# Second MoE layer: four short token lists in one unit on four 32-column strips, and each set's down product behind its own up product

## What was changed

An L set becomes one unit of four experts on four strips of 32 columns. Every set is now exactly one unit, so partial-row forms of the helpers go, and the inner turn, the silu, the product and the copies always take 128 rows. On TensorE the down product of set n comes behind the up product of set n itself, with the turns of set n+1 and the sum of set n-1 in between. The two halves of the rows' turn get a bank each (0 and 1), and the down halves are worked in the order 1, 0.

```diff
         if kind == 'L':
             n = LIGHT // 4
-            sets.append((FULL[1] + MIDDLE // 2 + j, [((r + 2 * n * g, r + 2 * n * g + n), [(64 * g, 64 * g + 32), (64 * g + 32, 64 * g + 64)])
-                                                     for g in range(2)]))
+            sets.append((FULL[1] + MIDDLE // 2 + j, [(tuple(r + n * q for q in range(4)), [(32 * q, 32 * q + 32) for q in range(4)])]))
...
+HALVES = (1, 0)
...
                 if latent(l):
                     turn_stream()
+                    pe.wait_ge(m_sem(l, 'xg_loaded0'), 16)
                     for half in range(2):
-                        turn_of_set(0, half, 0)
-                    for u in range(n_units + 1):
-                        if u < n_units:
...
-                            set_up(n % 2, STRIPS[u], [expert_views(expert_slot(l, first_load[u] + m))[0] for m in range(len(units[u]))])
-                        turns = u + 1 < n_units and begins(u + 1)
-                        if u == 0:
+                        set_turn(0, half)
+                    for n in range(N_SETS):
+                        up_of_set(n)
+                        if n == 0:
                             start_sum()
-                        if turns:
-                            turn_of_set(SET_OF[u + 1], 0, u)
-                        if u == 2:
-                            pe.wait_ge(m_sem(l, 'hhT_done'), 2)
-                            lists_rest(bank[0])
-                        for n in range(N_SETS):
-                            if LAST_UNIT[n] == u - 2:
-                                accumulate(n)
-                        if u >= 1:
-                            down_of_unit(u - 1, 0)
-                        if turns:
-                            turn_of_set(SET_OF[u + 1], 1, u)
-                        if u >= 1:
-                            down_of_unit(u - 1, 1)
...
+                        if n + 1 < N_SETS:
+                            pe.wait_ge(m_sem(l, f'xg_loaded{(n + 1) % RING}'), 16 * ((n + 1) // RING) + 16)
+                            set_turn((n + 1) % RING, 0)
+                        if n >= 1:
+                            accumulate(n - 1)
+                        if n == 2:
+                            lists_rest(bank[3])
+                        pe.wait_ge(m_sem(l, 'inner_done'), n + 1)
+                        pe.wait_ge(m_sem(l, 'xgT_dve'), min(n + 2, N_SETS))
+                        set_inner_turn(n % 2)
+                        if n + 1 < N_SETS:
+                            set_turn((n + 1) % RING, 1)
+                        if n == 2:
+                            wait('DVE', 'rt.tok2', l)
+                        down_of_set(n)
...
                 if latent(l):
-                    sets_walk(set_inner, set_rows_half, set_out_half, lambda u: None)
+                    set_rows_half(0)
+                    for n in range(N_SETS):
+                        if n + 1 < N_SETS:
+                            set_rows_half(n + 1)
+                        set_inner(n)
+                        set_select(n)
+                        set_out(n)
```

More of the change, by code:

```diff
@@ L56 @@
 N_SETS = len(SETS)
-SET_OF = [q for q, (_, units) in enumerate(SETS) for _ in units]
 STRIPS = [at for _, units in SETS for _, at in units]
[L59 to L69, removed]
+HALVES = (1, 0)
 def moe_units(l):
@@ L790, in build @@
                             ('cum+', 'n+', 'rv+', 'rk+', 'qg+', 'kdec+'), ('cum', 'rv', 'rk', 'n', 'qg', 'kdec'))
[L792 to L801, removed]
-                if u >= 1:
-                    out(u - 1)
-                if u < n:
-                    inner(u)
         def first_visit(i, d):
@@ L1383, in set_turn @@
                     for c in range(4 * half, 4 * half + 4):
-                        last = tr(bank[0][:, P * (c % 4):P * (c % 4) + P], xg[:, r, c::KD])
+                        last = tr(bank[half][:, P * (c % 4):P * (c % 4) + P], xg[:, r, c::KD])
                     last.then_inc(m_sem(l, 'xg_turned'), 1)
@@ L1393, in set_up, with set_inner_turn @@
                     last.then_inc(m_sem(l, 'up_done'), 1)
-                def set_inner_turn(r, rows):
+                def set_inner_turn(r):
                     for c in range(2):
-                        last = pe.transpose(bank[0][:, P * c + rows.start:P * c + rows.stop], hh[rows, r, c::2], ident[rows, rows])
+                        last = tr(bank[0][:, P * c:P * c + P], hh[:, r, c::2])
                     last.then_inc(m_sem(l, 'inner_turned'), 1)
@@ L1411, in add_set @@
                     for i in range(NLAT):
-                        for half in range(2):
+                        for half in HALVES:
                             last = mm(bank[4 + 2 * i + half][:], SEL[:, q, P * i:P * i + P], yy[:, r, 512 * half:512 * half + 512], False, last_set)
@@ L1434, in start_sum @@
                     last.then_inc(m_sem(l, 'acc_done'), 1)
[L1436 to L1455, removed]
+                def up_of_set(n):
+                    pe.wait_ge(m_sem(l, 'xgT_dve'), n + 1)
+                    pe.wait_ge(m_sem(l, 'xgT_act'), n + 1)
+                    loads = range(first_load[n], first_load[n] + len(units[n]))
+                    for k in loads:
+                        pe.wait_ge(st.sem(f'gu{k % SLOTS}_loaded'), 32 * times_loaded(l, k))
+                    set_up(n % 2, STRIPS[n], [expert_views(expert_slot(l, k))[0] for k in loads])
@@ new lines, in down_of_set @@
+                def down_of_set(n):
+                    pe.wait_ge(m_sem(l, 'hhT_done'), n + 1)
+                    loads = range(first_load[n], first_load[n] + len(units[n]))
+                    for k in loads:
+                        pe.wait_ge(st.sem(f'dn{k % SLOTS}_loaded'), 16 * times_loaded(l, k))
+                    for half in HALVES:
+                        if half == 0 and n + 1 < N_SETS:
+                            pe.wait_ge(m_sem(l, 'xgT_act'), n + 2)
+                        set_down(n % 2, STRIPS[n], [expert_views(expert_slot(l, k))[1] for k in loads], half)
@@ L1457, in accumulate @@
                 def accumulate(n):
                     pe.wait_ge(m_sem(l, 'sel_done'), n + 1)
-                    pe.wait_ge(m_sem(l, 'yy_dve'), 2 * LAST_UNIT[n] + 2)
+                    pe.wait_ge(m_sem(l, 'yy_dve'), 2 * n + 2)
                     add_set(n % RING, n % 2, n == N_SETS - 1)
@@ L1464, in _ @@
                     turn_stream()
+                    pe.wait_ge(m_sem(l, 'xg_loaded0'), 16)
                     for half in range(2):
-                        turn_of_set(0, half, 0)
-                    for u in range(n_units + 1):
-                        if u < n_units:
[L1469 to L1474, removed]
-                            set_up(n % 2, STRIPS[u], [expert_views(expert_slot(l, first_load[u] + m))[0] for m in range(len(units[u]))])
-                        turns = u + 1 < n_units and begins(u + 1)
-                        if u == 0:
-                            start_sum()
-                        if turns:
-                            turn_of_set(SET_OF[u + 1], 0, u)
-                        if u == 2:
-                            pe.wait_ge(m_sem(l, 'hhT_done'), 2)
-                            lists_rest(bank[0])
-                        for n in range(N_SETS):
-                            if LAST_UNIT[n] == u - 2:
-                                accumulate(n)
-                        if u >= 1:
-                            down_of_unit(u - 1, 0)
-                        if turns:
-                            turn_of_set(SET_OF[u + 1], 1, u)
-                        if u >= 1:
-                            down_of_unit(u - 1, 1)
[L1493 to L1498, removed]
@@ L1547, in _ @@
                                 pe.wait_ge(m_sem(l, 'inner_done'), q + 1)
-                                set_inner_turn(0, slice(0, P))
+                                set_inner_turn(0)
                                 pe.wait_ge(m_sem(l, 'hhT_done'), q + 1)
                                 pe.wait_ge(m_sem(l, 'yy_dve'), 2 * more * e + 2 * (n_units + k))
-                                set_down(0, [(0, P)], [dn], 0)
-                                set_down(0, [(0, P)], [dn], 1)
+                                for half in HALVES:
+                                    set_down(0, [(0, P)], [dn], half)
                                 pe.wait_ge(m_sem(l, 'sel_done'), n + 1)
@@ L2248, in set_rows_half, with set_inner @@
                     dve.tensor_copy(xgT[:, n % 2, 0:512], bank[0][:]).then_inc(m_sem(l, 'xgT_dve'), 1)
+                def set_inner(n):
+                    dve.wait_ge(m_sem(l, 'silu_done'), n + 1)
+                    tt(hh[:, n % 2, :], sg[:, n % 2, :], bank[2][:, FF:2 * FF]).then_inc(m_sem(l, 'inner_done'), 1)
                     if n < 2:
@@ L2251, in set_rows_half @@
                             list_round(HALF // 8 + 4 * n + q)
[L2253 to L2257, removed]
+                    if n == 2:
+                        wait('PE', 'rt.rest', l)
```

(84 more changed lines are left out.)

## The computation

```python
for l in range(DEPTH):                     # 2 layers
    ...                                    # attention, scans, projections
    h = rmsnorm(x, norm2_g[l]) * (1.0 + mod[:, 4]) + mod[:, 3]
    f = moe_ffn(h, w_router[l], ..., w_gate[l], w_up[l], w_down[l], ...)
    x = x + mod[:, 5] * f
return rmsnorm(x, final_norm_g)

def body(y, blk):                          # one block of tokens of expert e
    t_idx, wb, e = blk
    xb = xpad[t_idx]
    hb = jax.nn.silu(xb @ w_gate[e]) * (xb @ w_up[e])
    yb = (hb @ w_down[e]).astype(f32) * wb[:, None]
    return y.at[t_idx].add(yb), None
```

## Baseline

| | |
|---|---|
| time, median of three | 2163.13 us |
| profiled execution, its own time | 2166.95 us |
| its span | 2165.1 us |
| PE busy | 2038.8 us, 94% |
| DMA share of the chain that ended last | 13% |
| PE share of that chain | 76% |
| data moved | 552.60 MB, mean 255 GB/s |
| PE busy, 1600 to 2150 us (sum of eleven stretches of 50 us) | 520.6 us |
| mean granted TensorE clock over the span | 0.98 |

### One profiled run, no edit

The page is one execution under the profiler, slowest core; times in us unless marked ns, Lnnn a source line. Parts: engine busy times, 40 slices in busy tenths (PEclk is TensorE's granted clock), DMA queues, the critical chain, the costliest instruction groups (busy, mean ns, idle before and its releaser), DMA issues.

```text
span 2165.1 us, 33945 instructions
## 1 busy us (share of the span) xinstructions
PE 2038.8 (94%) x13884; PEld 1106.2 (51%) x13884; DVE 688.0 (32%) x1571; ACT 472.2 (22%) x1097; POOL 250.2 (12%) x299
## 2 busy tenths in 40 slices
PE   6999998999998999999999998899998999999998
PEld 3444567985443444444444666579873333232332
DVE  2031277652561111111112441667352111111112
ACT  2112275432301111111111211554320000000001
POOL 0001021210111111111110000023010010000100
PEclk9999999999999999999999999999999999999999
DMA  9688520001099999999996510100049999999994
GB/s 392 226 308 268 176 33 2 4 4 63 39 364 421 424 425 422 411 419 416 418 414 263 205 58 27 52 2 4 7 192 410 376 416 373 390 393 384 412 395 200
DMA packets 137191, 552.60 MB, mean 255 GB/s; under 512 B 24926, under 2 KB 63531, under 8 KB 87243
## 3 DMA queue, kind: packets, MB, share of 16 engines
q1 hardware_dynamic: 111643, 496.24, 57.0%
q0 software_dynamic: 18048, 32.24, 4.5%
q10 hardware_dynamic: 7344, 21.90, 2.5%
HBM read 545.19 MB, written 32.39 MB: 267 GB/s over the span
## 4 chain that ended last, share of the span: by engine, by line
PE 76%; DMA 13%; DVE 6%; ACT 2%; SPq 2%; issue 2%; DVEq 0%; ACTq 0%; POOLq 0%
PE bank L902 70%; DMA ring<-in_moe_w_up 8%; PE bank L905 6%; DMA ring<-in_w_ada 2%; DMA arena<-in_moe_w_up 1%; DMA ring<-y_rows 1%; DVE arena L1609 1%; SPq L654 1%; ACT arena L2391 1%; DVE h_t L1609 1%; DVE arena L1612 0%; ACT L2391 0%; DVE ring L1609 0%; DVE arena L2190 0%; DVE arena L2188 0%
## 5 line engine op out<-in xcount | busy, mean ns | idle before, releaser
L902 PE MATMUL bank<-ring,arena 128*64 128x512 f32 (+5 forms) x2688 | 686.4, 506 | 33.2 <-DMA ring<-in_moe_w_up 22.6
L902 PE MATMUL bank<-arena 64*64 64x64 f32 (+8 forms) x5696 | 655.2, 319 | 25.5 <-DMA arena<-in_moe_w_up 6.6
L902 PEld LDWEIGHTS bank<-arena 64*64 64x64 f32 (+6 forms) x5696 | 325.9, 144 | 223.4 <-issue 198.5
L902 PEld LDWEIGHTS bank<-ring,arena 64*64 64x64 f32 (+4 forms) x2688 | 245.9, 142 | 314.5 <-issue 303.2
L2388 ACT ACTIVATE arena<-bank 128x256 f32<-128x256 f32 (+6 forms) x462 | 203.9, 453 | 708.8 <-PE bank L902 367.6
L1609 DVE TENSOR_TENSOR arena<-arena,bank 128x256 f32<-128x256 f32 (+2 forms) x110 | 46.7, 425 | 604.1 <-ACT arena L2391 583.3
L905 PEld LDWEIGHTS bank<-cst,arena 128*128 128x128 f32 (+2 forms) x1046 | 134.5, 173 | 125.0 <-issue 98.6
L902 PE MATMUL bank<-ring,h_t 128*128 128x384 f32 (+5 forms) x704 | 191.1, 428 | 0.0
L905 PE MATMUL bank<-cst,arena 128*128 128x128 f32 (+2 forms) x1046 | 159.7, 288 | 10.3 <-ACT arena L2388 3.9
L2391 ACT ACTIVATE arena<-bank 128x256 f32<-128x256 f32 (+2 forms) x88 | 34.8, 395 | 589.4 <-PE bank L902 589.3
L902 PEld LDWEIGHTS bank<-ring,h_t 128*128 128x128 f32 x704 | 117.0, 191 | 67.7 <-issue 8.0
(11 more groups left out here) (211 smaller groups left out, 1451.1 us busy)
## 6 DMA issues: line engine op xcount, KB each, us to landing
ring<-in_moe_w_gate SPq DMA_DIRECT2D x78, 1024.0 KB, 14.4
ring<-in_moe_w_up SPq DMA_DIRECT2D x78, 1024.0 KB, 18.4
ring<-in_moe_w_down SPq DMA_DIRECT2D x78, 1024.0 KB, 15.6
arena<-in_moe_w_gate SPq DMA_DIRECT2D x50, 1024.0 KB, 15.4
arena<-in_moe_w_up SPq DMA_DIRECT2D x50, 1024.0 KB, 18.9
arena<-in_moe_w_down SPq DMA_DIRECT2D x50, 1024.0 KB, 15.6
ring<-in_w_ada SPq DMA_DIRECT2D x52, 576.0 KB, 6.0
ring<-in_w_in SPq DMA_DIRECT2D x12, 1152.0 KB, 11.1
```

Of the source, the lines that this page charges most:

```text
L902: return pe.matmul(o, a, b, start=first, stop=last)
```

## Measured

Change in run time: -1.7%.

The kernel after takes 2128.01 us (median of four, 2125.75 to 2131.94) against 2163.86 us of the kernel before: ratio 0.983, 95% interval 0.9812 to 0.9848. Its profiled execution took 2125.75 us, with a span of 2123.9 us.

What follows compares the result with a forecast made beforehand. Weight transfers were taken to bound the second layer's experts: 1607 plus 500 us plus about 8 of stalls ends near 2115, plus 14.6 behind gives 2130 of span, median 2 below, stated as 2129 us; range 2116 to 2146.

Steps and rivals of the forecast that it cites:

- the transfers bound it: Second layer's experts: 210.01 MB of weights and gathered rows at 420 GB/s need 500 us from 1607 and bound the stage.
- other limit: TensorE in the second layer's experts: about 16 us for each set, near 390 us in all, well under the transfers' 500.
- the down loads: Weight queue before: they wait for a product behind the next unit's up product; 350.7 us in all, much of it covered.
- four strips to run at once: TensorE matmuls: four strips overlap as two do, so an L set falls from 21.4 us to about 10.7.
- 107 us of TensorE's work given back: TensorE, ten L sets: shorter up and down products on four strips free some 107 us.
- the end of the transfers at 2115 us: Second layer's weight transfers: from 1607 for 500 us plus about 8 us of stalls, they end near 2115.
- 8 us of stalls: Weight transfers: about 8 us lost at the stage's start and around the P-W-P sets.
- the 2135 of the prediction: Kernel before: transfers taken from about 1607 to 2135 us, some 528; the last load placed at 2135.61.
- 14.6 us behind the transfers: End of the span: after the last load, a down product of 3.65 us and then 10.9 us to the end.
- the median 2 us under the profiled span: Last step from span to time: a span of 2130 us gives a median 2 below it.
- The other side: TensorE gets a low clock or four strips do not overlap, exposing about 2 us per set: near 2191 us; slower 0.04.

## Looking back

### Why the prediction was right, and where its sizes were off

**The main cause.** The change took 35.9 us off (2163.86 to 2128.01), most of it because the weight transfers no longer wait for slots: between 1620 and 2100 us they move 418 GB/s instead of 394, and the weights are in at 2106.3 us of the span instead of 2139.6. With only the new order (each unit's down product behind its own up product, L sets still in two units) the kernel took 2138.3 us against 2164.89 before, at 421 GB/s, and its weights were in at 2106.2: the order is what cured the transfers. (It came with a bank for each half of the rows' turn; no run takes the two apart.) The four strips are worth the rest, 10.3 us between the medians of two sessions, and the traces place it behind the last transfer, where 17.6 us remain instead of 31.5. With only the strips, in the old order, the kernel took 2368.41 us: 203.5 us slower than before.

**What bounds the stage.** The prediction said that the transfers bound it after the change: about 210 MB at 420 GB/s, 500 us from 1607 us. That held: they took 499 us. It was tested by leaving out three of four sum matmuls of every set but the last, some 60 us of TensorE's work: the kernel after became only 6.6 us shorter by it (and 2.9 of them lie ahead of the stage in the profiles), the kernel before 27.6. The prediction's other limit, 16 us of TensorE for each set, was right too: the last P, W and P sets follow each other at 15.3 and 15.5 us. The Trainium skill, in "DMA: Bandwidth & Descriptors", section Where 436 GB/s comes from, names a fabric ceiling of 435 GB/s, and the trace agrees: no slice of 13.1 us moves more than 428 (slices of 1.5 us read up to 437). The section also says that loads from HBM are bound near 358 per core, which it works out as half of the 716 of two cores on one stack; here one core runs alone, its slices of 420 to 428 go past that figure, and the measurement decides.

**Why the transfers stalled before.** The prediction named the down loads, which wait for a product behind the next unit's up. That held: in the kernel before, a down load left at 1936.99 us, 14.4 us after the one before it and 0.04 us after up, sum and down had ended. What the prediction did not see is how far this depends on load and on the unit's size: with less TensorE work the same order costs little (2137.25 us; its transfers then took 500 us as well), and with four experts a unit it costs more than 200 us: one down load of a set then waits until the set's own up product, which needs all four experts' weights first, a sum and a down product are done, and every later load waits behind it in the queue (1721 to 1756 us in the set that was looked at).

**The strips.** The prediction took four strips to run at once, from two that did; the up product of four experts took 7.11 us at full clock, against 7.06 of two before. Its figure of 107 us of TensorE's work given back is no figure of time: the strips were worth 10 us here, since nothing but the end of the stage waited for TensorE. With the new order and L sets in two units, 17.3 us lay between the last weights and the last down product, with four strips 3.4.

**The forecast's sum.** It put the end of the transfers at 2115 us, with 8 us of stalls; they ended near 2106.3, some 8.7 sooner, so almost no stall was left. (One stall was left, where the prediction expected it: around the last P, W and P sets nothing was issued from 2075.60 to 2090.10 us, at a cost of some 2.6 us, which other slices above 420 GB/s made up for. Before, the last weights were in at 2139.6 us; the 2135 of the prediction is the moment at which their load was issued.)

It put 14.6 us behind the transfers, the last down product at once and then the rest; 17.6 were there. TensorE was late in the last P, W, P and L sets: from 2049.58 us the chain is TensorE without a wait for weights. The last up product did end just before the weights were in (2105.3 and 2106.3 us), but the sum of the set before, the inner turn and its copy stood between it and the down product, which began at 2109.68, 3.4 us after the weights. The prediction had nothing there.

And it took the median 2 us under the profiled span, as before, where it came 4.1 over the span of 2123.9. That term says nothing of the kernel: every execution takes 1.8 to 2.1 us more than its own span, and the profiled one happened to be slow before and the shortest of four after. Added up, the prediction's terms give 2129.6 of span and 2127.6 us, not the 2129 that it said; with -8.7, +3.0 and +6.1 they give 2128.0. So the mechanism was right, three sizes were off, and that the forecast stood 1 us from the measured 2128.01 is luck.

**The other side.** A slowdown was held possible if TensorE lost its clock or the strips did not overlap. The strips did overlap. The clock did fall (mean 0.91 against 0.97 between 1620 and 2100 us), and mostly at no cost, since TensorE had the time. One fall may have cost time: the up product at 2049.58 us took 9.52 us instead of 7.1, after 6.07 us of waiting, and it heads the stretch in which TensorE has no slack to the end. That is 2.4 us at most, and no run tests it. The real danger of this design was another one, that the strips come without the order.

### What to carry to other kernels

In a ring of weight slots, ask of each load which product must end before its slot is free, and what stands in front of that product on its engine: a product placed behind the next unit's weights makes transfers and compute take turns. With units of four experts in a ring of five slots that place was far dearer than with units of two, so a grouping that is good for TensorE can lose 200 us until the order is mended. Work taken from an engine that does not bind is worth only what its last units stand behind the last transfer.

### What the runs showed of the hardware that was not expected

TensorE's clock fell around waits for weights, once not before the work behind the wait had begun. Windows of the kernel after: a wait, the up product of four strips behind it, and the same product elsewhere.

```profile
1762.00:1766.60 4.60, 0.42 (x1) 0.00 (x1) 0.69 (x1) 0.00 (x0) 0.00 (x0) 1.00 1.03 422
1766.60:1775.40 8.80, 8.77 (x65) 2.89 (x65) 0.00 (x0) 0.00 (x0) 0.00 (x0) 0.81 1.02 425
2028.00:2035.10 7.10, 7.08 (x65) 2.43 (x65) 0.00 (x0) 0.00 (x0) 0.00 (x0) 1.00 1.02 421
```

In the wait the granted clock still is 1.00 (2.4 GHz); it is lower inside the product, which takes 8.80 us instead of 7.10. The timeline of that product shows the step.

```profile
1766.63 0.62 PE L875 MATMUL bank<-ring,arena 128*32 128x512 f32 x2 [4.21 <-DMA arena<-in_moe_w_up]
...
1767.06 0.62 PE L875 MATMUL bank<-ring,arena 128*32 128x512 f32 x2
...
1768.01 1.12 PE L875 MATMUL bank<-ring,arena 128*32 128x512 f32 x2
...
1768.86 1.12 PE L875 MATMUL bank<-ring,arena 128*32 128x512 f32 x2
...
1771.32 0.63 PE L875 MATMUL bank<-ring,arena 128*32 128x512 f32 x2
```

The first groups come 0.43 us apart, the four from 1768.01 on 0.75 to 0.85, and those from 1771.32 on 0.43 again: half the rate, 1.2 GHz, begins about 1.4 us into the product and not in the idle time ahead of it, and ends while the product still runs. It is not always so. Behind the longer wait of 6.07 us before 2049.58 the clock was low already within the idle time and stayed so for the first 5 us of the product:

```profile
2043.60:2049.50 5.90, 0.00 (x0) 0.00 (x0) 0.67 (x1) 0.00 (x0) 1.12 (x2) 0.85 1.02 408
2049.50:2054.50 5.00, 4.92 (x12) 1.64 (x14) 0.00 (x0) 0.00 (x0) 0.00 (x0) 0.50 1.02 424
```

And with the strips alone, the 19 us of idle TensorE from 1719 us on had a granted clock of 0.50 throughout, and the up product behind them took 9.35 us. In the kernel after, eight up products of L sets in the chain took 8.68 to 9.70 us against 7.11 at full clock: the loss is 1.6 to 2.6 us a set, and it stays hidden while the transfers bind.
